# Expert matmuls with the weights standing still and the tokens moving

**Profiler page.** The page is one execution under the profiler, slowest core; times in us unless marked ns, Lnnn a source line. Parts: engine busy times, 40 slices in busy tenths (PEclk is TensorE's granted clock), DMA queues, the critical chain, the costliest instruction groups (busy, mean ns, idle before and its releaser), DMA issues.

```text
span 3498.6 us, 48076 instructions
## 1 busy us (share of the span) xinstructions
PE 3319.5 (95%) x16936; PEld 2696.4 (77%) x16936; DVE 2054.1 (59%) x2412; ACT 1539.3 (44%) x1979; POOL 756.2 (22%) x653
## 2 busy tenths in 40 slices
PE   7999679999999769999999999999999999999996
PEld 4777557777777558888888888888888888888885
DVE  3666557777777655555555555555555555555766
ACT  3222166666666424334434444343344344443442
POOL 0111145555555400000000000000000000000656
PEclk9999889999999879999999999999999999999998
DMA  7555643333333345665655656656656556566773
GB/s 246 145 156 156 175 138 103 113 108 113 107 105 114 122 148 177 213 204 183 214 186 199 215 177 206 212 176 211 203 183 213 187 198 215 178 206 222 253 271 132
DMA packets 376808, 619.60 MB, mean 177 GB/s; under 512 B 19074, under 2 KB 147106, under 8 KB 376738
## 3 DMA queue, kind: packets, MB, share of 16 engines
q1 hardware_dynamic: 362500, 577.54, 49.4%
q0 software_dynamic: 10080, 36.97, 4.5%
q10 hardware_dynamic: 4160, 4.19, 0.4%
HBM read 544.59 MB, written 74.07 MB: 177 GB/s over the span
## 4 chain that ended last, share of the span: by engine, by line
PE 57%; DVE 2%; issue 2%; ACT 1%; POOL 1%; DMA 0%; POOLq 0%; ACTq 0%; DVEq 0%
PE ps_b L2012 28%; PE ps_a L2012 26%; PE ps_et L1953 2%; ACT w_hi L1380 1%; DVE w_lo L1383 1%; DVE hid L1893 1%; POOL rstd L1709 0%; PE ps_i L1943 0%; DVE stats L1840 0%; DMA xg<-tok_scr,index 0%; POOL tile L1715 0%; DMA spare<-res_scr,index_near 0%; POOL tile L1713 0%; POOL spare L1713 0%; POOL spare L1715 0%
## 5 line engine op out<-in xcount | busy, mean ns | idle before, releaser
L1383 DVE TENSOR_TENSOR w_lo<-raw,w_hi 128x2048 fp32r<-128x2048 f32 x384 | 899.1, 2342 | 955.8 <-ACT w_hi L1380 955.8
L1380 ACT ACTIVATE w_hi<-raw 128x2048 fp32r<-128x2048 f32 x384 | 735.8, 1916 | 1259.0 <-PE ps_a L2012 669.0
L1781 POOL DMA_INDIRECT res_scr<-y,index_out x30 | 68.1, 2272 | 1590.0 <-DVE y L1834 1471.7
L2012 PE MATMUL ps_b<-w_hi,xt_hi 128*128 128x512 f32 x1024 | 402.7, 393 | 0.0
L2012 PE MATMUL ps_a<-w_hi,xt_hi 128*128 128x512 f32 x1024 | 400.7, 391 | 0.0
L2012 PE MATMUL ps_b<-w_hi,xt_lo 128*128 128x512 f32 x1024 | 399.3, 390 | 0.0
L2012 PE MATMUL ps_b<-w_lo,xt_hi 128*128 128x512 f32 x1024 | 399.2, 390 | 0.0
L2012 PE MATMUL ps_a<-w_hi,xt_lo 128*128 128x512 f32 x1024 | 399.0, 390 | 0.0
L2012 PE MATMUL ps_a<-w_lo,xt_hi 128*128 128x512 f32 x1024 | 398.7, 389 | 0.0
L1083 DVE TENSOR_TENSOR pt_lo<-ps_pt,pt_hi 128x512 fp32r<-128x512 f32 x320 | 217.7, 685 | 113.1 <-ACT pt_hi L937 111.0
L930 ACT ACTIVATE prob<-ps_s,neg_max 128x641 f32<-128x641 f32 x256 | 202.9, 794 | 89.6 <-DVE neg_max L1069 88.9
(11 more groups left out here) (265 smaller groups left out, 6149.4 us busy)
## 6 DMA issues: line engine op xcount, KB each, us to landing
raw<-in_moe_w SPq DMA_DIRECT2D x192, 2048.0 KB, 7.9
k_in<-kt_scr SPq DMA_DIRECT2D x64, 384.0 KB, 4.0
first_ring<-in_ada_w SPq DMA_DIRECT2D x22, 1024.0 KB, 11.9
qt_scr<-first_ring SPq DMA_DIRECT2D x64, 256.0 KB, 4.0
q_in<-qt_scr SPq DMA_DIRECT2D x64, 256.0 KB, 3.5
v_in<-v_scr SPq DMA_DIRECT2D x64, 192.0 KB, 3.2
kt_scr<-late SPq DMA_DIRECT2D x16, 512.0 KB, 3.8
xa_in<-in_x SPq DMA_DIRECT2D x16, 512.0 KB, 4.0
```

Of the source, the lines that this page charges most:

```text
L1380: eng.activation(self.w_hi[b][:], src, ACT.Copy).then_inc(self.w_hi_done, 1)
L1383: eng.tensor_tensor(self.w_lo[b][:], src, self.w_hi[b][:].bitcast(F32), ALU.subtract).then_inc(self.w_lo_done, 1)
L1781: pool.indirect_dma_start(scratch["res"], bass.IndirectOffsetOnAxis(ap=index_out[s][:], axis=0), y[:, s, :], None, compute_op=ALU.add).the ...
L2012: last = pe.matmul(acc[:, s, :], x[:, k0 + k, rows], w[b][:, k, :], start=(first and k == 0 and i == 0), stop=(stop and k == KH - 1 and i ...
```

**Old kernel.**

- median time: 3499.47 us
- profiled execution: 3500.47 us, span 3498.6 us
- TensorE (PE) busy: 3319.5 us (95%)
- VectorE (DVE) busy: 2054.1 us (59%)
- ScalarE (ACT) busy: 1539.3 us (44%)
- chain that ended last: PE ps_b L2012 28%, PE ps_a L2012 26%, PE ps_et L1953 2%
- experts, 2000 to 2500 us: PE 499.26, DVE 266.91, ACT 202.81 us busy; granted clock 1.00

**Reference program.**

```python
xg = tokens chosen by the expert                       # 256 x 1024, one set for each of 16 experts
hid = silu(einsum("becd,edf->becf", xg, w1)) * einsum("becd,edf->becf", xg, w3)   # 256 x 2048
y = einsum("becf,efd->becd", hid, w2) * gate           # 256 x 1024
```

**Modification.** For w1 and w3 a 128x128 block of the weights now stands still and the turned tokens move. The high and low parts of the tokens lie side by side in one tile (xt), so that one matmul of 512 columns gives w_hi by both parts and one of 256 columns adds w_lo by the high part into the left half. The products come out turned (hidden columns on the partitions), so hid is not transposed any more. The two halves have to be added: ScalarE copies the right half out of PSUM and VectorE adds the left. A unit now covers all of the contraction for 256 hidden columns, and its result goes to one of three pairs of PSUM banks. The transposes of the tokens keep one bank. In the code before the experts, several semaphores are merged into one (picked).

```diff
+        FIRST = {4 * (q // 2) + q % 2 + 1: q for q in range(PAIRS)}
+        SECOND = {4 * (q // 2) + q % 2 + 3: q for q in range(PAIRS)}
+        LOWER = {4 * (q // 2) + q % 2 + 4: q for q in range(PAIRS)}
+        TURN_X = {4 * FC + 1 + f: f for f in range(FILLS)}
...
         def _(act):
+                    if u in FIRST:
+                        q = FIRST[u]
                         act.wait_ge(used, SUBS * e + u)
+                        wait(act, hid_done, PAIRS * e + q - 1)
+                        act.activation(act_out[q % 2][:], ps[(u - 1) % RING_PS][:, :, d.CAP:2 * d.CAP],
+                                       ACT.Copy).then_inc(right_moved, 1)
+                        act.wait_ge(added_up, 2 * PAIRS * e + u)
+                        act.activation(act_out[q % 2][:], act_out[q % 2][:], ACT.Silu).then_inc(activated, 1)
+                    if u in SECOND:
+                        q = SECOND[u]
+                        act.wait_ge(used, SUBS * e + u)
+                        if q > 1:
+                            act.wait_ge(lo_done, done_before(e, q - 1))
+                        act.activation(hid[q % 2][:], ps[(u - 1) % RING_PS][:, :, d.CAP:2 * d.CAP],
+                                       ACT.Copy).then_inc(right_moved, 1)
+                        act.wait_ge(hid_done, PAIRS * e + q + 1)
+                        act.activation(ht_hi[:, 2 * q:2 * q + 2, :], hid[q % 2][:], ACT.Copy).then_inc(hi_done, 1)
                     if u in TURN_X and more:
+                        split_x(act, e, TURN_X[u], "hi")
                     if more or u + RING < SUBS:
                         convert(act, e, u + RING, "hi")
...
         def _(dve):
                     if u == 1 and more:
                         make_hot(e + 1)
+                    if u in FIRST:
+                        q = FIRST[u]
+                        dve.wait_ge(right_moved, 2 * PAIRS * e + u)
+                        dve.tensor_tensor(act_out[q % 2][:], ps[(u - 1) % RING_PS][:, :, 0:d.CAP], act_out[q % 2][:],
+                                          ALU.add).then_inc(added_up, 1)
+                    if u in SECOND:
+                        q = SECOND[u]
+                        dve.wait_ge(right_moved, 2 * PAIRS * e + u)
+                        dve.tensor_tensor(hid[q % 2][:], ps[(u - 1) % RING_PS][:, :, 0:d.CAP], hid[q % 2][:],
+                                          ALU.add).then_inc(added_up, 1)
+                        dve.wait_ge(added_up, 2 * PAIRS * e + u)
+                        dve.wait_ge(activated, PAIRS * e + q + 1)
+                        dve.tensor_tensor(hid[q % 2][:], hid[q % 2][:], act_out[q % 2][:], ALU.mult).then_inc(hid_done, 1)
+                    if u in LOWER:
+                        q = LOWER[u]
+                        dve.wait_ge(hi_done, done_before(e, q + 1))
+                        dve.tensor_tensor(ht_lo[:, 2 * q:2 * q + 2, :], hid[q % 2][:],
+                                          ht_hi[:, 2 * q:2 * q + 2, :].bitcast(F32), ALU.subtract).then_inc(lo_done, 1)
...
                     if u in TURN_X and more:
+                        split_x(dve, e, TURN_X[u], "lo")
                     if more or u + RING < SUBS:
                         convert(dve, e, u + RING, "lo")
...
         def _(pe):
+            def turn_x(e, f):
+                bank = bank_x(e, f)
+                pe.wait_ge(gathered, 16 * NS * (e + 2))
+                if not isinstance(e, int) or e >= 0:
+                    pe.wait_ge(lo_done, done_before(e, PAIRS + f))
...
                     if u < 4 * FC:
+                        acc = ps[u % RING_PS]
+                        hi, lo = (w[b][:].rearrange("p (k n) -> p k n", k=d.KD) for w in (w_hi, w_lo))
+                        if u == 0:
+                            wait(pe, added_up, 2 * PAIRS * e)
+                        elif u < RING_PS:
+                            wait(pe, y_done, 2 * NS * (e - 1) + NS * u)
+                        else:
+                            pe.wait_ge(added_up, 2 * PAIRS * e + u - RING_PS + 1)
+                        for f in range(2):
+                            cols = slice(f * P, (f + 1) * P)
+                            for k in range(d.KD):
+                                if u == 0 and f == 0 and k % 2 == 0:
+                                    pe.wait_ge(lo_done, done_before(e, k // 2 + 1 - FILLS))
+                                pe.matmul(acc[:, f, :], hi[:, k, cols], xt[:, k].rearrange("p a n -> p (a n)"),
+                                          start=(k == 0), stop=False)
+                                last = pe.matmul(acc[:, f, 0:d.CAP], lo[:, k, cols], xt[:, k, 0, :],
+                                                 start=False, stop=(k == d.KD - 1))
```

More of the change, by code:

```diff
@@ L1358, in __init__ @@
         self.raw = [sb(f"raw{b}", [P, 2 * self.KH, BANK]) for b in range(self.RAW)]
-        self.w_hi = [sb(f"w_hi{b}", [P, self.KH, BANK], F32R) for b in range(self.RING)]
-        self.w_lo = [sb(f"w_lo{b}", [P, self.KH, BANK], F32R) for b in range(self.RING)]
+        self.w_hi = [sb(f"w_hi{b}", [P, self.KH * BANK], F32R) for b in range(self.RING)]
+        self.w_lo = [sb(f"w_lo{b}", [P, self.KH * BANK], F32R) for b in range(self.RING)]
         self.raw_loaded = [sem(f"raw_loaded{b}") for b in range(self.RAW)]
@@ L1375, in convert @@
         b, r = u % self.RING, (u // 2) % self.RAW
-        src = self.raw[r][:, (u % 2) * self.KH:(u % 2 + 1) * self.KH, :]
+        if u % self.SUBS < 4 * self.FC:
+            src = self.raw[r][:, :, (u % 2) * BANK // 2:(u % 2 + 1) * BANK // 2]
+        else:
+            src = self.raw[r][:, (u % 2) * self.KH:(u % 2 + 1) * self.KH, :]
+        w_hi, w_lo = (w.rearrange("p (k n) -> p k n", k=src.shape[1]) for w in (self.w_hi[b][:], self.w_lo[b][:]))
         wait(eng, self.used, n - self.RING + 1)
@@ L1379, in convert @@
             eng.wait_ge(self.raw_loaded[r], 16 * ((self.PIECES // self.RAW) * e + (u // 2) // self.RAW + 1))
-            eng.activation(self.w_hi[b][:], src, ACT.Copy).then_inc(self.w_hi_done, 1)
+            eng.activation(w_hi, src, ACT.Copy).then_inc(self.w_hi_done, 1)
         else:
             eng.wait_ge(self.w_hi_done, n + 1)
-            eng.tensor_tensor(self.w_lo[b][:], src, self.w_hi[b][:].bitcast(F32), ALU.subtract).then_inc(self.w_lo_done, 1)
+            eng.tensor_tensor(w_lo, src, w_hi.bitcast(F32), ALU.subtract).then_inc(self.w_lo_done, 1)
 def choice(nc, d, io, scratch, const, stream, aff, slot_of, tables):
@@ L1425, in choice @@
         branched, counted, summed, judged = sem("branched"), sem("counted"), sem("summed4"), sem("judged")
[L1426 to L1428 removed]
+        picked, ranked = sem("picked"), sem("ranked")
         iotas, tables_done, row_loaded = sem("iotas"), sem("tables_done"), sem("row_loaded")
@@ L1492, in _ @@
             dve.wait_ge(judged, NB)
-            dve.tensor_copy(best_wide[:], option[NB % 2][:, 3:4].broadcast_to([P, P])).then_inc(best_done, 1)
+            dve.tensor_copy(best_wide[:], option[NB % 2][:, 3:4].broadcast_to([P, P])).then_inc(picked, 1)
             dve.wait_ge(wide_turned, 2)
-            dve.tensor_copy(best[:], ps_a[:, 0:d.E]).then_inc(best_done, 1)
-            dve.wait_ge(best_done, 2)
-            dve.tensor_tensor(above[:], aff[:], over_tiles(best[:]), ALU.is_gt).then_inc(masks_done, 1)
@@ L1498, in _ @@
-            dve.tensor_tensor(equal[:], aff[:], over_tiles(best[:]), ALU.is_equal).then_inc(masks_done, 1)
-            dve.wait_ge(masks_done, 1)
+            dve.tensor_copy(best[:], ps_a[:, 0:d.E]).then_inc(picked, 1)
+            dve.wait_ge(picked, 2)
+            dve.tensor_tensor(above[:], aff[:], over_tiles(best[:]), ALU.is_gt).then_inc(picked, 1)
+            dve.tensor_tensor(equal[:], aff[:], over_tiles(best[:]), ALU.is_equal).then_inc(picked, 1)
+            dve.wait_ge(picked, 3)
             with nc.allow_low_precision(reason="counts up to 16 are exact"):
-                dve.tensor_reduce(count[:], above[:].rearrange("p t e -> p e t"), AX_X, ALU.add).then_inc(missing_done, 1)
+                dve.tensor_reduce(count[:], above[:].rearrange("p t e -> p e t"), AX_X, ALU.add).then_inc(picked, 1)
@@ L1502, in _ @@
             dve.wait_ge(ranked, 2)
-            dve.tensor_scalar(missing[:], ps_n[0][:, 0:d.E], -1.0, float(d.CAP), ALU.mult, ALU.add).then_inc(missing_done, 1)
-            dve.wait_ge(missing_done, 2)
+            dve.tensor_scalar(missing[:], ps_n[0][:, 0:d.E], -1.0, float(d.CAP), ALU.mult, ALU.add).then_inc(picked, 1)
+            dve.wait_ge(picked, 6)
             dve.tensor_tensor(early[:], ps_r[:, 0:NE].rearrange("p (t e) -> p t e", e=d.E), over_tiles(missing[:]),
-                              ALU.is_le).then_inc(chosen_done, 1)
@@ L1507, in _ @@
[L1507 to L1510, removed]
+                              ALU.is_le).then_inc(picked, 1)
+            dve.wait_ge(picked, 7)
+            dve.tensor_tensor(early[:], early[:], equal[:], ALU.mult).then_inc(picked, 1)
+            dve.wait_ge(picked, 8)
```

(137 more changed lines are left out.)

**Predicted.** TensorE sets the end of the experts' stage, but would wait for a serial ScalarE-VectorE hand-over: +13 - 3.5 - 0.5 + 0.5 = +9.5 us per expert, about 140 us in 15; forecast 3635 us, 3540 to 3710 eight times in ten.

**After the run.** Slower: a run takes 6.5% more time than it did.

| | before | after |
|---|---|---|
| median time | 3499.93 us (4 runs) | 3727.77 us (3726.35 to 3733.24, 4 runs) |
| ratio | | 1.0653, 95% interval 1.0634 to 1.0671 |
| span of the profiled execution | 3498.6 us | 3724.2 us |
| TensorE busy | 3319.5 us (95%) | 3357.8 us (90%) |
| mean granted clock of TensorE | 0.978 | 0.954 |

What follows compares the result with a forecast made beforehand.

Steps and rivals of the forecast that it cites:

- The clock after the stop: TensorE's clock behind its wait at unit 17: the forecast's sum per expert holds no term for it.
- the last experts: Not treated apart: the net of +9.5 us per expert was taken as about 140 us in 15 experts.
- the price of the matmul pairs: TensorE's w1 and w3 units: 5.44 us, up to 5.55 if 8 extra instructions cost a little; +0.5 us in the net.
- The chain: ScalarE-VectorE hand-over: 9.9 us, 7 x 5.5 + 8 x 6.2 = 88, then 4.2 and 0.7: about 103 us from unit 0's end.
- a stop of 12 to 14 us: TensorE stands still at unit 17, before turning the next expert's tokens, waiting for the last ht_lo, in 15 experts.
- the 89 us: Time after which TensorE, undisturbed, was to have finished unit 16.
- the transposes: 32 transposes of the hidden rows per expert removed from TensorE: 3.5 us per expert, some 56 us in all.
- the old wait for hid: TensorE's old waits for hid fall away: 0.5 us less per expert.
- Three weight buffers absorb nothing of it: At unit 17 the weight buffers were to hide none of TensorE's 12 to 14 us standstill per expert.

**Why the direction was right and the size too small.**

The main cause is what was forecast. For each of an expert's 16 units for w1 and w3, ScalarE and VectorE have to make the high and low part of later weights (w_hi, w_lo) and, with the change, to add two halves and take SiLU, or to add, multiply and split off the high part of the hidden rows (ht_hi), each with the other's result in hand. Both work in program order, so this becomes one serial chain from engine to engine, and TensorE stands still for the chain's end, the last low part of the hidden rows (ht_lo), when it comes to turn the next expert's tokens. The number that shows it: with SiLU and ht_hi merely put one step later on ScalarE, and the turnings at units 20 to 23 in place of 17 to 20, the kernel took 3499.6 us, against 3727.8 with the change alone and 3499.9 before. Either edit alone left 1.35% (later turnings, 3545.9 us) or 2.7% (later SiLU and ht_hi, 3593.6 us).

The forecast was 3635 us, at most 3710; 3727.8 was measured, a loss of 228 us where 135 was forecast. Two steps failed. The clock after the stop was put at nothing and cost 2.1 us per expert, some 30 us. And the last experts were taken like the others, at 6 to 10 us, and cost 50. A third, the price of the matmul pairs, was mis-sized, but most of that came off the stop, since the stop ends when the chain ends. The steps one by one:

- The chain, about 103 us from the end of unit 0 to the last ht_lo, by steps of 5.5 and 6.2 us. This was right: from the w_hi at 2475.20 us, just behind the end of unit 0, to the turning at 2577.27 it is 102.1 us, by steps of 5.40 and 6.21 us.
- TensorE at the end of unit 16 after 89 us, hence a stop of 12 to 14 us. The stop was 11.05 us, as TensorE itself came later: 2566.2 - 2474.9 = 91.3 us after the end of unit 0, of which 0.8 are the index matmuls (they find the rows of the next expert), which the 89 us left out. By an estimate from the same trace the stop is made up of 4.9 us for w_hi, w_lo and ht_lo behind unit 16, 4.1 for the comparison of 4.42 us (one_hot) ahead of the first add, and 2.6 for 15 steps of 5.83 us on average against units of 5.66, less the 0.8.
- The pairs of matmuls (512 columns by w_hi, 256 by w_lo) add 0.5 us per expert. This term was mis-sized, and it did not agree with the 89 us, which are 16 units of 5.55 us and so hold 1.8 us for the pairs. A unit of 16 pairs took 5.65 to 5.66 us and not 5.44 to 5.55, so some 3.4 us per expert, about what the transposes had saved. All that the pairs add between unit 0 and the turning shortens the stop. Stop and pairs together are 14.5 us, where the forecast had 13.5.
- The clock after the stop was left out. In the kernel after, TensorE ran nothing for the 11.05 us, the granted clock went to 0.50, the lower of its two levels (1.2 of 2.4 GHz), and the first work after it was slow. Four transposes and the 24 matmuls of unit 17 took 2585.32 - 2577.27 = 8.05 us, where the same work took 5.93 us in the next unit (to 2591.25): 2.1 us per expert. The Trainium skill names the same two clocks, in "TensorE: Matmul & The Clock Gate", section "What's actually happening"; the trace agrees with them.

Stretches of the kernel after (us, busy us and number of PE, PEld, DVE, ACT, POOL, granted clock, DMA share, GB/s):

```profile
2564.00:2570.00 6.00, 2.23 (x10) 1.50 (x8) 3.38 (x4) 2.92 (x3) 0.00 (x0) 1.00 0.73 255
2570.00:2577.00 7.00, 0.00 (x0) 0.00 (x0) 4.98 (x6) 2.43 (x2) 0.00 (x0) 0.61 0.22 81
2577.00:2579.00 2.00, 1.73 (x6) 1.58 (x7) 0.22 (x1) 0.57 (x1) 0.00 (x0) 0.50 0.45 72
2579.00:2581.00 2.00, 2.00 (x6) 1.57 (x5) 0.69 (x1) 0.02 (x1) 0.00 (x0) 0.50 0.96 359
2581.00:2583.00 2.00, 2.00 (x8) 1.59 (x8) 0.00 (x0) 0.00 (x0) 0.00 (x0) 0.82 1.05 404
2583.00:2585.00 2.00, 2.00 (x10) 1.65 (x10) 0.00 (x0) 0.00 (x0) 0.00 (x0) 1.00 0.58 213
```

- Together, per expert: 11.05 (stop) + 2.1 (clock) + 3.4 (pairs) - 3.5 (transposes) - 0.2 (the old wait for hid, in a middle expert) = 12.9 us, and 12.75 was measured. The forecast had 9.5, which is 45 us too little over 14 experts, and 30 of these 45 are the clock.
- The last experts were taken like the others: "140 us in 15 experts". This is the other half of the miss. Between the last index matmuls, which run early in expert 14, and the end the change cost 50 us, where the forecast had some 6 to 10 (9.5 us once, less the transposes of the last expert). There the finishing of the output tiles is in the same programs of the same engines. In the kernel after:

```profile
3416.85 2.29 DVE L1388 TENSOR_TENSOR w_lo<-raw,w_hi 128x2048 fp32r<-128x2048 f32 x1 [2.58 <-ACT w_hi L1385]
3419.06 1.28 DVE L1868 BATCH_NORM_STATS2 stats<-spare 128x6 f32<-128x512 f32 x2
...
3420.75 0.68 DVE L1924 TENSOR_TENSOR hid<-ps_e,hid 128x512 f32<-128x512 f32 x1
```

The statistics of a tile follow w_lo on VectorE, and so stand ahead of the next add for which ScalarE waits; the stop before the turning grows to 16.0 us, and TensorE waits 17.5 us inside w1 and w3 units, which it does not in the middle experts. That these 50 us come mostly of the same chain is shown by the kernel with SiLU and ht_hi put later: 290.6 us of this stretch, against 330.4 with the change alone and 280.3 before. With the turnings put later as well it was 282.0 us, and it was 321.5 with the later turnings alone. The shares of statistics, normalisation and GpSimd's scales in it were not taken apart.

- "Three weight buffers absorb nothing of it, since the wait is for the end of the chain" was right for the place where the turnings stood. With them three units later, units 17 and 18 hid nearly the whole lag, and an expert took 138.0 us with the chain unchanged.

The Trainium skill states the rule behind the chain, in "PSUM — Partial Sum Buffer", section "Engine vs sequencer instructions": the queues of ScalarE, VectorE and GpSimd are strictly first in, first out. The trace agrees: w_hi, whose buffer was free, stood behind a SiLU that waited 2.48 us.

**What to carry to other kernels.**

Two engines that are busy 45% and 60% of the span can still set the pace, when each waits for the other in every step: add up the chain of one turn of the loop (here, from start to start, 1.94 us from w_hi to w_lo, 2.20 to the add, 0.72 to SiLU and 0.54 to the next w_hi, 5.40 in all, and 0.81 more after every w3 unit) and set it beside TensorE's unit (5.66 us), not the busy shares. These steps are 5.83 us on average and too long by only 0.17 us a unit; but a chain without slack also never makes up for a single long operation, here the 4.42 us ahead of the first add. An operation that needs another engine's answer of the same step goes a step later in its program, behind work whose inputs are ready; and the first wait for the last result of such a chain goes as late as it can. When such a step is added to a loop, look also at the rounds that carry other work, such as a last round with the output in it.

**What the runs showed of the hardware.**

A 512-column and a 256-column matmul, each with its own 128x128 float32 weights, take 0.354 us as a pair (10 pairs in 3.54 us), where the columns alone at the price of the 512-column form (0.227 us) make 0.340: the starts are about 0.24 and 0.12 us apart. A weight load is shown with 0.19 us. That for the next 512-column matmul is shown from the start of the 256-column matmul on, only 0.12 us before the matmul that it serves (2534.99 and 2535.11 us in the kernel with both edits), and yet a pair costs only 0.014 us more than its columns. So most of what the shown load overhangs did not hold TensorE up; where the 0.014 us go was not taken apart.

A stop of TensorE costs more than its length. After one of 4.93 us (in the kernel with only SiLU and ht_hi put later) the granted clock was 0.50 from 2518 to 2520 us, and four transposes and a unit took 7.40 us from start to start (2518.18 to 2525.58), where the next such round took 5.92 us (to 2531.50). In the kernel after, behind 11.05 us, it was 8.05 us.
